# A hybrid decoder layer on eight cores: how many hidden blocks of the MLP are computed tile by tile ahead of the MLP stage

## Chip, cores and metric

The kernel runs on all 8 cores of one Trainium2 chip, each core with its own share of the tokens. The metric is the device time in microseconds of the slowest core.

## The reference, cut to what matters

The layer reads x (1, 2048, 1024) in float32. It is a pre-norm decoder layer: an input projection feeds two groups of attention heads (A: sliding window with sinks; B: a mixture of three dilated windows), their outputs are concatenated and projected, and an MLP with a squared relu follows.

```python
def reference(...):
    h = x
    for layer in range(DEPTH):                       # DEPTH = 1
        hn = rms_norm(h, attn_norm_gain[layer])
        proj = hn @ w_in[layer]
        ...                                          # qk norm, rotary, both attentions
        mix = jnp.concatenate([oa.reshape(b, s, WIDTH_QA), ob.reshape(b, s, WIDTH_B)], axis=-1)
        h = h + mix @ w_out[layer]
        hn = rms_norm(h, mlp_norm_gain[layer])
        h = h + jnp.square(jax.nn.relu(hn @ w_up[layer])) @ w_down[layer]
    return h
```

D_MODEL is 1024 and D_FF is 4096.

## The kernel before, in words

Each core owns 256 query rows, two token tiles of 128, and no core talks to another. There are two stages, each a block of engine programs of its own, with a barrier of all engines between them.

The first stage (split_phase, line 322) does the input projection, both attentions, the output projection and the start of the MLP. Its order is a list written out by schedule (line 216): each engine walks through the same list and emits its own part of each step, so the list sets the order on every engine, and semaphores tie the engines together. All products are done in float32 split in two parts (hi and lo, fp32r), so one product is three matmuls: hi x hi, lo x hi, hi x lo. ScalarE rounds to hi, VectorE subtracts to get lo.

The end of the list (the tail, lines 285 to 314) is what matters here. There "out" is an output projection step of one tile, "h" (VectorE, residual) adds the residual and multiplies with the gain, "turn_h" (line 995) transposes the rows of a tile in two halves of four 128x128 blocks on TensorE, after which ScalarE (line 639) and VectorE (line 846) write the hi and lo parts of the transposed rows, and "up" (first_hidden, line 1092) computes one block of 128 hidden units for the first token tile alone: up_products (line 1117) issues 24 matmuls (lines 1123 to 1125), 8 blocks of the contraction by three parts, with the weights as the stationary operand and the transposed rows as the moving one, into one half of the columns of a bank of up_ps. The list ends (line 313) with

```python
    tail += [out[1][-1], ("h", 1), ("up", 0), ("turn_h", 1, 0), ("turn_h", 1, 1), ("up", 1)]
```

Four pieces of MLP weights are loaded and split in the first stage (EARLY_MLP, line 63): up 0, up 1, down 0, up 2.

The second stage (mlp_phase, line 1138) has one loop over 32 blocks of 128 hidden units, in the order up 0, up 1, down 0, up 2, down 1, up 3, and so on (mlp_order, line 1129). An up step computes the hidden block in up_ps, bank f % 2; ScalarE takes relu (line 1212) and square (line 1214), VectorE splits it (lines 1234 and 1236). A down step multiplies it with its 1024 output columns, for both tiles, in 12 matmuls of 512 columns (line 1274), accumulated over all 32 blocks in proj_ps and s_ps. Weights come through a ring of four staging buffers (SyncE, line 1184), are rounded by ScalarE (line 1202) and split by VectorE (line 1225). For the first two hidden blocks, whose first tile is already done, only the second tile is computed here (128 columns); from the third on both tiles are (256 columns):

```python
                    tiles = [ROW_TILES[1]] if f < 2 else sorted(ROW_TILES)
                    columns = hidden_columns(1) if f < 2 else slice(0, TOK)
```

At the end VectorE scales and adds (line 1249) and SyncE stores. The barrier between the stages shows in the trace under line 335: a drain on each engine's queue, then event semaphores, first on GpSimd's queue.

Of the kernel before, what the change touches and what calls it, by code (L numbers as in the profile page):

```python
# [45 lines left out]
TOK = Q_TILES * P  # L46
# [14 lines left out]
IN_PIECES = 2 + 4 * UNITS  # L61
OUT_PIECES = (HEADS_A + HEADS_B) * HD // P
EARLY_MLP = 4

PIECES_1 = IN_PIECES + OUT_PIECES + EARLY_MLP
X_RING = 3
# [4 lines left out]
ROW_TILES = (10, 9)  # L71
# [6 lines left out]
def wait(eng, sem, count):  # L78

    if count > 0:  # L80
        eng.wait_ge(sem, count)
# [134 lines left out]
def schedule():  # L216
# [72 lines left out]
    out = [[("out", t, m) for m in OUT_ORDER] for t in range(Q_TILES)]  # L289
    keys, mixed = turn_group("k_b", u, 4) + turn_group("k_b", u, 8), [("turn_m", t, 1) for t in range(Q_TILES)]  # L290
    tail = [("norm", GROUP_AT["k_b", u, 8]), ("norm_root", GROUP_AT["k_b", u, 8])]
# [18 lines left out]
        elif k > scored and len(out[1]) > 1:  # L310
            tail.append(out[1].pop(0))
    tail += out[1][:-1] + [("turn_m", 1, 2), ("turn_h", 0, 0), ("turn_h", 0, 1)]
    tail += [out[1][-1], ("h", 1), ("up", 0), ("turn_h", 1, 0), ("turn_h", 1, 1), ("up", 1)]
    return steps + tail


# [5 lines left out]
def split_phase(nc, x, positions, attn_gain, w_in, w_out, mlp_gain, w_up, w_down, head_gains, sinks, far_mask,  # L322
# [7 lines left out]
    FIRST, REST = slice(0, D // 2), slice(D // 2, D)  # L330
    NEAR_W = [r - FAR_W for r in ROW_B]
    steps = schedule()
    use = turn_uses(steps)
    mlp_pieces = mlp_order(w_up.shape[0])
# [776 lines left out]
def hidden_columns(t):  # L1111

    first = P * (ROW_TILES[t] - min(ROW_TILES))
    return slice(first, first + P)


def up_products(nc, out, weights, slot, rows, first_tile, tiles):

    w_hi, w_lo = (t[:, slot, :].rearrange("p (k n) -> p k n", n=P) for t in weights)
    rows_hi, rows_lo = (t[:, first_tile:first_tile + tiles, :, :] for t in rows)  # L1120
    KT = w_hi.shape[1]
    for k in range(KT):
        nc.tensor.matmul(out, w_hi[:, k, :], rows_hi[:, :, k, :], start=(k == 0), stop=False)  # L1123
        nc.tensor.matmul(out, w_hi[:, k, :], rows_lo[:, :, k, :], start=False, stop=False)  # L1124
        ins = nc.tensor.matmul(out, w_lo[:, k, :], rows_hi[:, :, k, :], start=False, stop=(k == KT - 1))  # L1125
    return ins
# [11 lines left out]
def mlp_phase(nc, w_up, w_down, out, w_hi, w_lo, xT_hi, xT_lo, h, acc, up_ps):  # L1138
# [7 lines left out]
    with ExitStack() as ctx:  # L1146
# [30 lines left out]
        @block.sync  # L1177
        def _(sp):
            for n in range(EARLY_MLP, len(order)):
                k = n - EARLY_MLP  # L1180
                kind, f = order[n]

                wait(sp, w_lo_done, k - STAGES_2 + 1)
                sp.dma_start(stage[:, k % STAGES_2, :], w_up[f] if kind == "up" else w_down[f]) \
                    .then_inc(w_landed[k % STAGES_2], 16)
            for t in range(Q_TILES):
                for c in range(OC):
                    sp.wait_ge(y_ready, OC * t + c + 1)
                    cols = slice(512 * c, 512 * (c + 1))
                    sp.dma_start(out[t * P:(t + 1) * P, cols], y[:, t, cols]).then_inc(y_stored, 16)  # L1190
            sp.wait_ge(y_stored, 16 * Q_TILES * OC)

        @block.scalar
        def _(act):
            def round_piece(n):
                if not EARLY_MLP <= n < len(order):
                    return
                k = n - EARLY_MLP

                used(act, n - SLOTS)  # L1200
                act.wait_ge(w_landed[k % STAGES_2], 16 * (k // STAGES_2 + 1))
                nc.scalar.activation(w_hi[:, (IN_PIECES + n) % SLOTS, :], stage[:, k % STAGES_2, :], ACT.Copy) \  # L1202
                    .then_inc(w_hi_done, 1)
# [14 lines left out]
        def _(dve):  # L1218
            def split_piece(n):
                if not EARLY_MLP <= n < len(order):  # L1220
                    return
                k = n - EARLY_MLP
                slot = (IN_PIECES + n) % SLOTS
                dve.wait_ge(w_hi_done, k + 1)
                nc.vector.tensor_tensor(w_lo[:, slot, :], stage[:, k % STAGES_2, :], w_hi[:, slot, :].bitcast(F32),  # L1225
                                        ALU.subtract).then_inc(w_lo_done, 1)
# [25 lines left out]
        @block.tensor  # L1252
        def _(pe):
            for n, (kind, f) in enumerate(order):
                slot = (IN_PIECES + n) % SLOTS
                wait(pe, w_lo_done, n - EARLY_MLP + 1)
                if kind == "up":

                    wait(pe, relu_done, f - 1)

                    tiles = [ROW_TILES[1]] if f < 2 else sorted(ROW_TILES)
                    columns = hidden_columns(1) if f < 2 else slice(0, TOK)
                    ins = up_products(nc, up_ps[:, f % 2, columns], (w_hi, w_lo), slot, (xT_hi, xT_lo), tiles[0], len(tiles))
                    ins.then_inc(up_done, 1)
                else:

                    pe.wait_ge(hid_lo_done, f + 1)
                    hi, lo = hid_hi[:, f % 2, :], hid_lo[:, f % 2, :]
                    for t in range(Q_TILES):
                        tok = hidden_columns(t)  # L1270
                        for stat, w, begins, ends in ((hi, w_hi, f == 0, False), (hi, w_lo, False, False),
                                                      (lo, w_hi, False, f == F - 1)):
                            for c in range(OC):
                                ins = nc.tensor.matmul(acc[t][:, c], stat[:, tok], w[:, slot, 512 * c:512 * (c + 1)],  # L1274
                                                       start=begins, stop=ends)
                        ins.then_inc(rows_done, 1)
# [141 lines left out]
```

## Time and profile before

| what | value |
|---|---|
| time, median of 2 runs | 532.54 us (532.09 to 532.99) |
| the profiled execution | 533.74 us, span of its slowest core 532.0 us |
| spans of the eight cores | 523.4 to 532.0 us |
| TensorE busy (matmul) | 502.6 us, 94% |
| VectorE, ScalarE, GpSimd busy | 60%, 48%, 25% |
| bytes moved by DMA on one core | 57.79 MB, mean 109 GB/s |

The span runs from the first to the last instruction of a core; the time of an execution is a little longer. Times in the rows are microseconds from the start of the span unless marked ns. PE is TensorE's matmul, PEld its weight load, DVE VectorE, ACT ScalarE, POOL GpSimd, SP SyncE; a q behind a name is that engine's instruction queue. PEclk is the granted TensorE clock, 1.00 being 2.4 GHz and 0.50 being 1.2 GHz. The ends of matmuls are modelled, so distances are best taken from start to start.

### The profile page before, as it was taken

The numbers are of one execution on the slowest core, as the hardware profiler recorded it, in microseconds if no ns is written. First come the engines' busy times: TensorE is split into PE (matmuls) and PEld (weight loads), VectorE is DVE, ScalarE is ACT, GpSimd is POOL, SyncE is SP. The second block draws the span as 40 slices with busy tenths as digits, with TensorE's granted clock in tenths as the row PEclk, the third lists the DMA queues.
The fourth block names the chain that finished last, engine by engine and source line by source line (L and its number), as shares of the span: only waits on it lengthen the run. The fifth ranks groups of instructions, "written<-read, shape, count | busy, mean of one in ns | idle before, by whom it ended". The sixth has DMA issues, their size and how long they took to land. (4 is left out here: it accounts for less than half of the span.)

```text
span 532.0 us, 9745 instructions; the slowest of 8 cores (523.4 to 532.0 us)
## 1 busy us (share of the span) xinstructions
PE 502.6 (94%) x3695; PEld 471.9 (89%) x3695; DVE 316.8 (60%) x646; ACT 256.0 (48%) x480; POOL 131.0 (25%) x260
## 2 busy tenths in 40 slices
PE   4959999989999899999999999999999999999996
PEld 4958898989999899999999788898988989989985
DVE  2575658577446773477856675636555555555553
ACT  3756844535336263355544444254454454454450
POOL 2112389580732715335314300000000000000000
PEclk9887999999999999999999999999999999999999
DMA  6473502111002110022221121066566665566532
GB/s 203 143 244 111 212 2 79 53 69 41 1 1 81 41 41 1 0 81 80 80 81 41 48 111 41 1 235 189 176 194 193 167 196 189 175 190 195 173 106 79
DMA packets 17470, 57.79 MB, mean 109 GB/s; under 512 B 2832, under 2 KB 2832, under 8 KB 17424
## 3 DMA queue, kind: packets, MB, share of 16 engines
q1 hardware_dynamic: 17424, 57.17, 34.0%
q8 instruction: 30, 0.49, 0.4%
q14 instruction: 16, 0.13, 0.1%
HBM read 56.11 MB, written 1.05 MB: 107 GB/s over the span
## 5 line engine op out<-in xcount | busy, mean ns | idle before, releaser
L1016 PE MATMUL proj_ps<-w_hi,xT_hi 128*128 128x256 f32 x456 | 134.7, 295 | 1.7 <-DVE w_lo L829 1.5
L1018 PE MATMUL proj_ps<-w_hi,xT_lo 128*128 128x256 f32 x456 | 130.0, 285 | 0.0
L1017 PE MATMUL proj_ps<-w_lo,xT_hi 128*128 128x256 f32 x456 | 130.0, 285 | 0.0
L1225 DVE TENSOR_TENSOR w_lo<-w_stage,w_hi 128x1024 fp32r<-128x1024 f32 x60 | 73.5, 1225 | 31.0 <-ACT w_hi L1202 31.0
L1016 PEld LDWEIGHTS proj_ps<-w_hi,xT_hi 128*128 128x128 f32 x456 | 88.4, 194 | 3.1 <-DVE w_lo L829 2.5
L1017 PEld LDWEIGHTS proj_ps<-w_lo,xT_hi 128*128 128x128 f32 x456 | 88.5, 194 | 0.3
L1018 PEld LDWEIGHTS proj_ps<-w_hi,xT_lo 128*128 128x128 f32 x456 | 88.2, 193 | 0.0
L1202 ACT ACTIVATE w_hi<-w_stage 128x1024 fp32r<-128x1024 f32 x60 | 63.1, 1052 | 29.6 <-PE s_ps L1274 29.5
L1123 PE MATMUL up_ps<-xT_hi,w_hi 128*128 128x256 f32 (+1 forms) x272 | 76.6, 282 | 0.5 <-PEq L335 0.3
L1125 PE MATMUL up_ps<-xT_hi,w_lo 128*128 128x256 f32 (+1 forms) x272 | 76.5, 281 | 0.0
L1124 PE MATMUL up_ps<-xT_lo,w_hi 128*128 128x256 f32 (+1 forms) x272 | 76.5, 281 | 0.0
L977 PE MATMUL t_ps<-ident,probs 128*128 128x128 f32 x304 | 49.3, 286 | 14.7 <-DMA probs<-x_in 12.6
L1123 PEld LDWEIGHTS up_ps<-xT_hi,w_hi 128*128 128x128 f32 x272 | 51.8, 191 | 2.3 <-issue 1.0
L977 PEld LDWEIGHTS t_ps<-ident,probs 128*128 128x128 f32 x304 | 37.5, 155 | 17.8 <-DMA probs<-x_in 13.3
L1124 PEld LDWEIGHTS up_ps<-xT_lo,w_hi 128*128 128x128 f32 x272 | 51.8, 190 | 1.2
L1125 PEld LDWEIGHTS up_ps<-xT_hi,w_lo 128*128 128x128 f32 x272 | 51.9, 191 | 0.0
L656 ACT ACTIVATE own_rows<-proj_ps,x_inv 128x128 f32<-128x128 f32 (+1 forms) x57 | 21.8, 382 | 58.2 <-PE proj_ps L1018 56.7
L726 POOL TENSOR_TENSOR w_stage<-w_stage,attn_gains 128x1024 f32<-128x1024 f32 (+1 forms) x18 | 32.8, 1838 | 34.4 <-DMA w_stage<-w_in_in 34.4
L1212 ACT ACTIVATE relu<-up_ps 128x256 f32<-128x256 f32 x32 | 12.4, 386 | 57.6 <-PE up_ps L1125 57.6
L1066 PEld LDWEIGHTS up_ps<-v_b,probsT 128*128 128x128 f32 x304 | 38.5, 192 | 1.5 <-DVE probsT L932 0.9
L1066 PE MATMUL up_ps<-v_b,probsT 128*128 128x64 f32 x304 | 39.2, 266 | 0.5 <-DVE probsT L932 0.5
L1234 DVE CAST hidden_hi<-hidden 128x256 fp32r<-128x256 f32 x32 | 9.4, 294 | 50.0 <-ACT hidden L1214 50.0
(127 smaller groups left out, 904.3 us busy)
## 6 DMA issues: line engine op xcount, KB each, us to landing
w_stage<-w_up_in SPq DMA_DIRECT2D x32, 512.0 KB, 4.2
w_stage<-w_down_in SPq DMA_DIRECT2D x32, 512.0 KB, 4.6
w_stage<-w_in_in SPq DMA_DIRECT2D x16, 512.0 KB, 3.4
probs<-x_in SPq DMA_DIRECT2D x10, 512.0 KB, 6.8
w_stage<-w_out_in SPq DMA_DIRECT2D x8, 512.0 KB, 3.8
w_stage<-w_in_in SPq DMA_DIRECT2D x4, 256.0 KB, 6.6
own_rows<-x_in SPq DMA_DIRECT2D x2, 512.0 KB, 3.7
layer_out<-y SPq DMA_DIRECT2D x4, 256.0 KB, 2.1
```

The source lines that it names most:

```text
L656: nc.scalar.activation(raw[:, first:first + width, :], proj_ps[:, c % 2, 0:width * HD].rearrange("p (h d) -> p h d", d=HD), ACT.Copy, scal ...
L726: nc.gpsimd.tensor_tensor(blocks, blocks, by, ALU.mult).then_inc(w_scaled, 1)
L977: ins = nc.tensor.transpose(t_ps[:, tu % 2, k, :], rows[:, (first + k) * P:(first + k + 1) * P], ident[:])
L1016: nc.tensor.matmul(out, xT_hi[:, t, k, :], hi[:, :, k, :], start=(k == 0), stop=False)
L1017: nc.tensor.matmul(out, xT_hi[:, t, k, :], lo[:, :, k, :], start=False, stop=False)
L1018: ins = nc.tensor.matmul(out, xT_lo[:, t, k, :], hi[:, :, k, :], start=False, stop=(k == KT - 1))
L1066: ins = nc.tensor.matmul(o_ps[:, gi % 2, 0:HD], pT[:, p_slot[gi, k], b * P:(b + 1) * P], v, start=(k + b == 0), stop=(k == len(groups) - 1 ...
L1123: nc.tensor.matmul(out, w_hi[:, k, :], rows_hi[:, :, k, :], start=(k == 0), stop=False)
L1124: nc.tensor.matmul(out, w_hi[:, k, :], rows_lo[:, :, k, :], start=False, stop=False)
L1125: ins = nc.tensor.matmul(out, w_lo[:, k, :], rows_hi[:, :, k, :], start=False, stop=(k == KT - 1))
L1202: nc.scalar.activation(w_hi[:, (IN_PIECES + n) % SLOTS, :], stage[:, k % STAGES_2, :], ACT.Copy) \
L1225: nc.vector.tensor_tensor(w_lo[:, slot, :], stage[:, k % STAGES_2, :], w_hi[:, slot, :].bitcast(F32), ALU.subtract).then_inc(w_lo_done, 1)
```

## The change

Only the first hidden block is computed for the first token tile ahead of the barrier. The second is no longer in the tail of the first stage; it is computed in the second stage, for both tiles at once. The number of such early blocks becomes a constant, used in both places.

```diff
 EARLY_MLP = 4
+EARLY_UPS = 1
...
     tail += out[1][:-1] + [("turn_m", 1, 2), ("turn_h", 0, 0), ("turn_h", 0, 1)]
-    tail += [out[1][-1], ("h", 1), ("up", 0), ("turn_h", 1, 0), ("turn_h", 1, 1), ("up", 1)]
+    tail += [out[1][-1], ("h", 1)] + [("up", f) for f in range(EARLY_UPS)] + [("turn_h", 1, 0), ("turn_h", 1, 1)]
     return steps + tail
...
-                    tiles = [ROW_TILES[1]] if f < 2 else sorted(ROW_TILES)
-                    columns = hidden_columns(1) if f < 2 else slice(0, TOK)
+                    tiles = [ROW_TILES[1]] if f < EARLY_UPS else sorted(ROW_TILES)
+                    columns = hidden_columns(1) if f < EARLY_UPS else slice(0, TOK)
                     ins = up_products(nc, up_ps[:, f % 2, columns], (w_hi, w_lo), slot, (xT_hi, xT_lo), tiles[0], len(tiles))
```

## Rows read from the trace of the kernel before

**Rows 1.** The page: the span, and each engine's busy time.

```profile
span 532.0 us, 9745 instructions; the slowest of 8 cores (523.4 to 532.0 us)
...
PE 502.6 (94%) x3695; PEld 471.9 (89%) x3695; DVE 316.8 (60%) x646; ACT 256.0 (48%) x480; POOL 131.0 (25%) x260
```

**Rows 2.** The cores: longest and shortest span, with the granted clock.

```profile
core 1: 532.0 us, clock 0.983
...
core 6: 523.4 us, clock 0.995
```

**Rows 3.** Windows of core 1: its start and the MLP stage (columns named on top).

```profile
core 1: us, PE busy (x) PEld busy (x) DVE busy (x) ACT busy (x) POOL busy (x), PEclk, DMA share, GB/s
...
0.00:50.00 50.00, 35.37 (x244) 34.54 (x245) 26.10 (x61) 26.77 (x51) 11.33 (x20) 0.83 0.60 186
...
346.00:526.00 180.00, 179.70 (x1150) 162.66 (x1149) 96.76 (x126) 88.25 (x128) 0.00 (x0) 1.00 0.57 176
```

**Rows 4.** TensorE's waits, core 1 (us in total, times, longest).

```profile
PE up_ps L1123 <- PEq L335: 0.3, 1, 0.3
```

**Rows 5.** TensorE's timeline, core 1, 342 to 358 us (start, duration, instruction).

```profile
342.77 1.06 PE L977 MATMUL t_ps<-ident,probs 128*128 128x128 f32 x8
343.58 0.31 PE L1123 MATMUL up_ps<-xT_hi,w_hi 128*128 128x128 f32 x1
...
346.76 0.30 PE L1123 MATMUL up_ps<-xT_hi,w_hi 128*128 128x128 f32 x1 [0.30 <-PEq L335]
...
352.14 0.68 PE L1274 MATMUL proj_ps<-w_hi,hidden_hi 128*128 128x512 f32 x2
...
354.99 0.28 PE L1123 MATMUL up_ps<-xT_hi,w_hi 128*128 128x256 f32 x1
...
357.86 0.63 PE L1274 MATMUL proj_ps<-w_hi,hidden_hi 128*128 128x512 f32 x2
```

**Rows 6.** The barrier on core 1: duration in ns, first and last start.

```profile
L335 POOLq EVENT_SEMAPHORE  x2: 17/17/17, 346.5 to 346.6; - x2
L335 ACTq DRAIN  x1: 681/681/681, 343.9 to 343.9; - x1
L335 PEldq DRAIN  x1: 2173/2173/2173, 344.3 to 344.3; - x1
L335 DVEq DRAIN  x1: 836/836/836, 344.6 to 344.6; - x1
```

**Rows 7.** ScalarE's and VectorE's timelines around the barrier, core 1.

```profile
343.43 1.09 ACT L639 ACTIVATE xT_hi<-t_ps 128x512 fp32r<-128x512 f32 x2 [4.35 <-PE t_ps L977]
344.06 1.29 DVE L846 TENSOR_TENSOR xT_lo<-t_ps,xT_hi 128x512 fp32r<-128x512 f32 x2 [1.60 <-ACT xT_hi L639]
...
350.65 1.06 ACT L1202 ACTIVATE w_hi<-w_stage 128x1024 fp32r<-128x1024 f32 x1 [0.15 <-DMA w_stage<-w_down_in]
...
350.85 0.43 DVE L1236 TENSOR_TENSOR hidden_lo<-hidden,hidden_hi 128x256 fp32r<-128x256 f32 x1
```

**Rows 8.** The chain that ended last, core 1: half of the first down projection.

```profile
353.75 1.40 PE s_ps L1274 x6
```

**Rows 9.** TensorE's pauses near the start, and windows behind them: cores 4, 0, 6.

```profile
9.09 0.66 PE L977 MATMUL t_ps<-ident,probs 128*128 128x128 f32 x4 [2.27 <-DMA probs<-x_in]
11.04 0.66 PE L977 MATMUL t_ps<-ident,probs 128*128 128x128 f32 x4 [1.28 <-DMA probs<-x_in]
12.00:13.00 1.00, 1.00 (x7) 1.00 (x7) 0.64 (x2) 1.00 (x3) 0.40 (x1) 0.50 1.04 344
...
35.90 1.17 PE L977 MATMUL t_ps<-ident,probs 128*128 128x128 f32 x8 [3.10 <-DMA probs<-x_in]
36.00:41.00 5.00, 5.00 (x31) 5.00 (x32) 3.43 (x14) 3.46 (x6) 1.99 (x2) 0.66 1.04 320
...
34.64 1.09 PE L977 MATMUL t_ps<-ident,probs 128*128 128x128 f32 x8 [2.22 <-DMA probs<-x_in]
36.00:41.00 5.00, 5.00 (x45) 5.00 (x44) 4.63 (x12) 3.69 (x7) 3.32 (x2) 1.00 1.01 302
```

## The prediction

> **What bounds the kernel now.** I read the page first: over the slowest core's span of 532.0 us TensorE is busy 94% of the time, every other engine at most 60% [rows 1]. Then the cores: the spans differ by 8.6 us, and the longer ones have the lower granted clock [rows 2]. The windows of core 1 say where: in the first 50 us TensorE is busy for 35 us at a granted clock of 0.83, in the MLP stage (from 346 us) for 179.70 of 180 us at clock 1.00 [rows 3]. So the spread of the cores is made before the place of the change, and behind that place TensorE works almost without a pause. A microsecond by which TensorE enters the MLP stage earlier or later is a microsecond at the end, on every core. That leaves one small place to look at, the seam between the two stages. The only wait there is 0.3 us, released by the barrier (line 335) [rows 4].
>
> **What TensorE does at the seam, before.** The timeline of TensorE [rows 5] shows 8 transposes of the second token tile from 342.77 to 343.83, then the 24 matmuls of the second hidden block for the first tile (the last part of the tail of the schedule) from 343.58 on, the barrier, and from 346.76 the MLP stage: two times 24 matmuls 128 columns wide, which last until the first down projection at 352.14. That is 5.38 us for 48, so 2.69 us for 24 (0.112 us each). The third hidden block, 256 columns wide, takes from 354.99 to 357.86: 2.87 us for 24 (0.120 us each).
>
> **Step 1, the removed block.** 24 matmuls and 24 weight loads go from the tail: 2.69 us of TensorE. Nothing but the barrier comes after them in their block, so the question is what the barrier waits for next. The barrier's records [rows 6] answer: TensorE's drain ends last, at 344.3 + 2.173 = 346.47; GpSimd's release follows at 346.5 and TensorE starts at 346.76, 0.29 us after the drain. VectorE's drain ends at 344.6 + 0.836 = 345.44 and ScalarE's at 343.9 + 0.681 = 344.58. They are late for a reason that the change doesn't touch: ScalarE rounds the transposed rows of the second tile from 343.43, and VectorE subtracts from 344.06 to 345.35 [rows 7]. These need the transposes, which stand ahead of the removed block and keep their time. So the removed block has been the cover for this conversion, and with it gone VectorE's end at 345.35 is the next to be late. The release moves from 346.47 to 345.44, by 1.03 us, and TensorE restarts at about 345.73 after a pause of some 1.9 us (from 343.83). Of the 2.69 us taken out, 1.66 come back as this pause.
>
> Bounds of this step: the drains' starts are given to 0.1 us, so 1.03 may be 0.93 to 1.13. If the way through the barrier takes longer when VectorE is last, there is no row for that; I allow another 0.29 us, a second passage as long as the one that is seen, so at least 0.93 - 0.29 = 0.64 us is won. The other end is that the pause disappears wholly, 2.69; the VectorE row excludes it as far as it can be read, and I keep it only as the far end of the range. I take 1.03, the value of the rows nearest to it.
>
> **Step 2, the wider block.** In the MLP stage the second hidden block now has 24 matmuls of 256 columns in place of 24 of 128: 2.87 in place of 2.69 us, +0.18 us on the path. Both forms have rows in this same stage and order (loads in turn with matmuls), so no bound beyond their rounding, some 0.05 us, is needed.
>
> **Step 3, what moves along.** The barrier also holds SyncE and ScalarE: the first four loads of MLP weights, the squares of the rows and the start of everything else in that stage move 1.03 us earlier with it. Cost nothing, with the cover: the first of these pieces is rounded at 350.65 and is used by the second down projection at 357.86, with 7 us between. The first down projection waits for the first hidden block, whose last part is written from 350.85 for 0.43 us, so until 351.28; TensorE arrives at 352.14, 0.86 us of room [rows 7]. After the change TensorE arrives there 0.85 us earlier and the hidden block 1.03 us earlier, so the room grows to 1.04 us. The weights of the second block are asked for by no new wait: all four early pieces were split before the barrier. The wait of the third hidden block is for the first one's relu, some 5 us old by then. No wait is added in the program; the one that gets longer, TensorE at the barrier, has only the MLP stage behind it.
>
> **Sum.** -1.03 + 0.18 = -0.85 us. The profiled execution took 533.74 us, 1.74 more than its span; it would come to 532.9. The median of the timed runs, 532.54, lies 1.20 below the profiled one, and the same shift gives 532.54 - 0.85 = 531.7 us. The two timed runs lie 0.9 us apart (532.09 and 532.99), as much as the effect, and about 2%, 10.7 us, is what a measurement can tell from no change here. So this is no measurable change by time, with a sign that only the trace can show.
>
> **A rule against it.** The rows show 0.112 us from one 128-column matmul to the next and 0.120 us for 256 columns [rows 5], nearly the same. The Trainium skill, in "TensorE: Matmul & The Clock Gate", section "Back-to-back issue gap", gives for isolated matmuls at the full clock 134 cycles for 128 and 262 for 256 columns, and says of streams with a weight load before each that the load counts too and the formula falls short at few columns. By the cycles alone, an estimate from that page, the wider block would cost 24 x 128 cycles at 2.4 GHz = 1.28 us more than the narrow one, not 0.18, and the sum would be +0.25 us, slower. The trace bears out the sentence on streams and not the isolated cycles.
>
> **Rivals.**
> (a) Nothing is won: the release stays where it was, since something else reaches the barrier at 346.4 or the loads delay the first MLP blocks. For it: the entry to the MLP stage has four loads at once, and the first down projection has only 0.86 us of room. Against it: the drains of all engines are in the records and none ends between 345.44 and 346.47; the MLP stage shows no wait of TensorE. It would give 532.5 + 0.18 = 532.7 at worst. Chance 6%.
> (b) Slower, the clock: TensorE's new pause of 1.9 us lets its clock fall from its level of 2.4 to that of 1.2 GHz in the first MLP blocks. What speaks for it: on core 4 a pause of 2.27 us, four transposes and a pause of 1.28 us were followed by a clock of 0.50; on core 0 a pause of 3.10 us was [rows 9]. Against it: on core 6 a pause of 2.22 us between stretches of full work left the clock at 1.00 [rows 9], and ahead of the new pause TensorE is busy for long. Its price: from 36 to 41 us core 0 did 31 matmuls and core 6 45, so it lost 14/45 of 5 us = 1.56 us. That would give -0.85 + 1.56 = +0.7, so 533.2 us. It decides from the point where the fall costs more than 0.85 us, about half of that stretch. Chance 4%.
> (c) Slower, the columns: a matmul costs by its columns. The down projections take 1.40 us for six of 512 columns [rows 8], 0.233 each, which by proportion is 0.117 for 256 and 0.058 for 128. The first agrees with its row and the second doesn't (0.112), so the narrow ones pay for something else, most likely the weight load between them. If the narrow block cost 24 x 0.058 = 1.40 us, step 2 would be +1.40 and the sum +0.4: 532.9 us. Chance 1%, since the narrow form was timed directly.
> (d) The whole 2.69 us is won less 0.18: 530.0 us. It needs the conversion of the second tile to be no condition of the barrier. Chance 2%.
> That the change doesn't do what it says I leave at nothing: the constant is 1, the tail then holds one early block, and the MLP stage takes 128 columns for the first block alone.
>
> **How the numbers follow.** The forecast of -0.85 us has 87%: 531.7 us. Its own range is -0.4 (-0.64 + 0.18 + 0.05) to -1.0 (-1.13 + 0.18 - 0.05), widened by the scatter of whole runs, about 1 us either way, which comes from the first 50 us. With (d) at the lower end and (a), (b) and (c) at the upper one I give 530.0 to 533.4. All cases lie far inside 10.7 us, so faster by over 2% has 1%, slower by over 2% 1% and within 2% 98%.
>
> **What would show it.** In the profile after: no matmul of the hidden block between the transposes and the barrier, a single pause of TensorE of 1.7 to 2.1 us there, and VectorE's drain as the last to end, 0.3 us before the restart. The granted clock stays 1.00 through it. 24 matmuls of 128 columns and then 24 of 256, with 5.56 us from the restart to the first down projection (5.38 before). From the transposes of the second tile to that projection 8.5 us in place of 9.37 (342.77 to 352.14). The page counts 24 matmuls fewer. Step 1 is wrong if TensorE restarts later than 0.5 us after VectorE's last subtraction; step 2 if the block of 256 columns takes over 3.0 us; step 3 if TensorE waits at the first or second down projection. The prediction as a whole is wrong if the distance of 9.37 us shrinks by less than 0.5 or by more than 1.3 us.

## The result, and the profile after

The changed kernel is slower: 1.0053 times the time of before (95% interval 1.0037 to 1.0070), about 2.8 us on 532.6, so about 535.4. The median of all its executions, 536.19 us, also holds executions in which a die was slowed whatever the kernel; the ratio leaves them out. The prediction was 531.7 us, with a range up to 533.4. The profiled execution took 534.46 us, with a span of 532.7 us.

The page of the changed kernel, its slowest core: the span, the engines, and the granted clock in 40 slices.

```profile
span 532.7 us, 9695 instructions; the slowest of 8 cores (524.4 to 532.7 us)
...
PE 503.4 (94%) x3671; PEld 472.5 (89%) x3671; DVE 316.8 (59%) x646; ACT 256.4 (48%) x480; POOL 130.7 (25%) x260
...
PEclk8898999999999999999999999989999999999999
```

24 matmuls are gone (3671 for 3695), and yet TensorE is busy 0.8 us longer [rows 1]. The two pages are of different cores, so the 0.8 us alone says little, but the line of the clock points to a place: an 8 stands in the 27th slice, at the seam. The kernel before has this there, nines all the way behind the start:

```profile
PEclk9887999999999999999999999999999999999999
```

The barrier of that core (core 7), duration in ns, then first and last start (line numbers are one higher than before):

```profile
L336 POOLq EVENT_SEMAPHORE  x2: 17/17/17, 343.9 to 344.0; - x2
...
L336 PEldq DRAIN  x1: 1358/1358/1358, 341.0 to 341.0; - x1
L336 ACTq DRAIN  x1: 681/681/681, 342.3 to 342.3; - x1
L336 DVEq DRAIN  x1: 839/839/839, 343.0 to 343.0; - x1
```

TensorE's drain now ends at 342.4 and VectorE's last, at 343.8; the release follows at once. In [rows 6] it was the other way round. TensorE's timeline on the same core:

```profile
341.21 1.06 PE L978 MATMUL t_ps<-ident,probs 128*128 128x128 f32 x8
344.12 0.30 PE L1124 MATMUL up_ps<-xT_hi,w_hi 128*128 128x128 f32 x1 [1.85 <-PEq L336]
344.26 0.28 PE L1125 MATMUL up_ps<-xT_lo,w_hi 128*128 128x128 f32 x1
...
345.33 0.41 PE L1126 MATMUL up_ps<-xT_hi,w_lo 128*128 128x128 f32 x1
345.54 0.41 PE L1124 MATMUL up_ps<-xT_hi,w_hi 128*128 128x128 f32 x1
...
349.06 0.41 PE L1125 MATMUL up_ps<-xT_lo,w_hi 128*128 128x256 f32 x1
349.28 0.41 PE L1126 MATMUL up_ps<-xT_hi,w_lo 128*128 128x256 f32 x1
...
352.91 0.63 PE L1275 MATMUL proj_ps<-w_hi,hidden_hi 128*128 128x512 f32 x2
```

Up to 344.12 all is as forecast: from the transposes to the restart 2.91 us (3.99 in [rows 5]), with an open pause of 1.85 us. Then the distance from one matmul to the next goes from 0.112 to 0.213 us, in the narrow block and in the wide one alike (0.22). The windows of core 7 show the granted clock, the third column from the right:

```profile
342.00:344.00 2.00, 0.27 (x3) 0.04 (x1) 1.29 (x2) 0.96 (x2) 0.00 (x0) 1.00 0.00 0
344.00:345.00 1.00, 0.88 (x7) 0.91 (x7) 0.00 (x0) 0.90 (x1) 0.00 (x0) 0.86 0.00 0
345.00:348.00 3.00, 3.00 (x16) 3.00 (x16) 0.00 (x0) 1.30 (x4) 0.00 (x0) 0.50 0.55 105
348.00:351.00 3.00, 3.00 (x16) 3.00 (x16) 0.72 (x2) 1.34 (x3) 0.00 (x0) 0.50 1.02 412
351.00:352.00 1.00, 1.00 (x8) 1.00 (x8) 0.45 (x1) 0.52 (x1) 0.00 (x0) 0.73 1.04 426
352.00:355.00 3.00, 3.00 (x18) 2.60 (x18) 1.57 (x4) 1.76 (x3) 0.00 (x0) 1.00 0.47 120
```

The clock is still 1.00 in the pause, falls to the level of 1.2 GHz some 0.6 us after the restart, and comes back at about 351.5. The shares missing from 1.00 add up to 2 x (0.14 + 6 x 0.50 + 0.27) = 6.8 us at half the clock. From the transposes to the first down projection it is 11.70 us instead of 9.37. Core 1 of the same execution, TensorE's timeline, is what the forecast meant:

```profile
337.72 1.06 PE L978 MATMUL t_ps<-ident,probs 128*128 128x128 f32 x8
340.63 0.30 PE L1124 MATMUL up_ps<-xT_hi,w_hi 128*128 128x128 f32 x1 [1.85 <-PEq L336]
346.25 0.63 PE L1275 MATMUL proj_ps<-w_hi,hidden_hi 128*128 128x512 f32 x2
```

8.53 us, with the same pause and the clock at 1.00. Over the eight cores this distance is 8.53 on two, 10.04 on one (3.4 us low) and 11.61 to 11.70 on five (6.8 us low); before, it is 9.37 or 9.38 on all eight. So there is a gain of 0.85 us on each core and, on most of them, a price of up to 3.2 us behind it.

### The profile page after: what moved, and what is told of

It is laid out like the page before. It is cut to its first block and busy times, and to the rows that moved or that the text cites. A ratio compares the mean times of both kernels' runs of the same rounds, so it can differ in the third digit from the quotient of the medians.

```text
span 532.7 us, 9695 instructions; the slowest of 8 cores (524.4 to 532.7 us)
## 1 busy us (share of the span) xinstructions
PE 503.4 (94%) x3671; PEld 472.5 (89%) x3671; DVE 316.8 (59%) x646; ACT 256.4 (48%) x480; POOL 130.7 (25%) x260
```

## The experiments

Theory C is the clock: the pause opened at the barrier lets it fall. Theory W is that the wider block, or entering the stage sooner, costs. L, in a later run, is that the low stretch has nothing to do with the width of the matmuls behind the pause. M is that the start scatters the time. Edits are shown against the changed kernel.

**The changed kernel again**, as the yardstick.

> The changed kernel as it is, as the yardstick on this chip. Theory C (clock): TensorE's pause of 1.85 us at the barrier lets its granted clock fall to 0.50 in the first MLP blocks on most cores, for 3 to 7 us; there the distance from the last transposes to the first down projection is 10.0 to 11.7 us, on the others 8.5 us (before: 9.37 on all). Time about 1.005 of before. Theory W (the wider block, or the earlier start of the MLP stage, costs): the same time; the distance long on all cores, whatever the clock. Theory M (scatter of the first 50 us): 1.000.

Measured: 1.0052 (1.0032 to 1.0071). Low clock behind the restart on seven of eight cores, for 6.8 us on six (distance 11.63 to 11.71) and 10.2 us on one (13.12); on the eighth 8.53. One core stayed low for longer than the 3 to 7 us expected. M is out, and which cores are hit changes from run to run.

**The wide block, with the pause covered.**

```diff
-... [("turn_h", 1, 0), ("turn_h", 1, 1)]
+... [("turn_h", 1, 0), ("turn_h", 1, 1)] + [("up", 1)]
```

> The second hidden block of the first tile is computed ahead of the barrier as before AND again in the wide block of the MLP stage (its early result is not used). So the wide block stands without the pause. C: granted clock 1.00 on every core from 335 to 360 us, distance 9.37 + 0.18 = 9.55 us on all eight, time +0.2 us, 1.000 of before. W: a time as of the changed kernel, 1.005.

Measured: 1.0001 (0.9985 to 1.0018), no low clock behind the restart on any core, distance 9.61 to 9.63 (9.55 expected). Core 0, TensorE's restart, then windows:

```profile
343.30 0.30 PE L1124 MATMUL up_ps<-xT_hi,w_hi 128*128 128x128 f32 x1 [0.30 <-PEq L336]
...
339.00:342.00 3.00, 3.00 (x30) 3.00 (x29) 1.29 (x2) 1.09 (x2) 0.00 (x0) 1.00 0.02 5
...
343.00:349.00 6.00, 5.70 (x50) 5.73 (x50) 0.97 (x3) 4.05 (x7) 0.00 (x0) 1.00 0.77 186
```

The first half of W falls: the wide block alone costs a quarter of a microsecond. The edit adds only the work that covers the pause, but with it the restart comes 1.08 us later, as before the change; whether entering the stage sooner costs is left to the next run.

**The pause filled with useless work.** first_hidden and up_products get an argument ks, the blocks of the contraction to do:

```diff
-... [("turn_h", 1, 0), ("turn_h", 1, 1)]
+... [("turn_h", 1, 0), ("turn_h", 1, 1)] + [("up", 1, range(4))]
...
-    for k in range(KT):
+    for k in ks:
```

> The changed kernel with 12 matmuls (half of the second hidden block for the first tile, the result not used) behind the transposes of the second tile: they keep TensorE busy for 1.34 us of the pause, and end before VectorE's last subtraction. C: the pause shrinks from 1.85 to about 0.5 us, the clock stays 1.00 on all cores, the release stays where VectorE puts it, distance 8.53 us on all eight, time 0.85 us under before (0.998). W: still about 1.005. A theory that these matmuls delay the release: distance over 8.6 us.

Measured: 0.9976 (0.9961 to 0.9991), a pause of 0.56 us. Adding useless work to the changed kernel makes it faster, and faster than before. The stage is entered as early as in the changed kernel (2.91 to 2.92 us after the transposes), so the second half of W falls too. But one part of the expectation missed: the distance is 8.52 to 8.54 on five cores, 10.08 on one, 11.61 and 11.63 on two. Core 0 of this kernel, windows:

```profile
338.00:340.00 2.00, 1.68 (x15) 1.72 (x16) 0.00 (x0) 1.71 (x3) 0.00 (x0) 1.00 0.40 57
340.00:346.00 6.00, 6.00 (x31) 6.00 (x31) 1.84 (x3) 2.34 (x5) 0.00 (x0) 0.51 0.88 329
```

and core 6, windows (restart at 342.26):

```profile
340.00:343.00 3.00, 2.44 (x23) 2.33 (x21) 1.29 (x2) 1.85 (x3) 0.00 (x0) 1.00 0.00 0
343.00:349.00 6.00, 6.00 (x48) 5.82 (x48) 0.75 (x3) 3.34 (x8) 0.00 (x0) 1.00 0.94 325
```

The same program, the same pause, and in 6 us 31 matmuls on one core against 48 on the other, the last of the 48 already the longer ones of the down projection. Here the clock fell nearly 2 us after the restart (338.32), with TensorE already at work again.

**The filler made useful.** The accumulation of the second block is split: k 0 to 3 of the first tile ahead of the barrier, the rest behind it.

```diff
+                    if f == 1:
+                        up_products(nc, up_ps[:, 1, hidden_columns(1)], (w_hi, w_lo), slot, (xT_hi, xT_lo), ROW_TILES[1], 1, range(4), False)
+                    ks = range(4 if f == 1 else 0, 8)
-                    ins = up_products(..., tiles[0], len(tiles))
+                    ins = up_products(..., tiles[0], len(tiles), ks)
```

The last argument, False, lets the second tile's first matmul begin without the start flag.

> The filler made useful: half of the contraction of the second hidden block (k 0 to 3) is accumulated for the first tile ahead of the barrier, behind the transposes; in the MLP stage k 0 to 3 follow for the second tile alone (12 narrow matmuls) and k 4 to 7 for both (12 wide ones). C: clock 1.00, distance 2.91 + 2.69 + 1.34 + 1.44 = 8.4 us on all cores, time 0.9 to 1.0 us under before (0.998), a hair under the filler. W: between before and the changed kernel (1.002), as half of the wide block is left.

Measured: distance 8.43 to 8.45 on all eight cores, no low clock, but 1.0006 (0.9986 to 1.0025) where 0.998 was expected. The mean over the cores is 0.8 us under before, near the expectation; the slowest core, set in the first 50 us, is not. The time of this kernel alone settles nothing.

**The pause alone.** Nothing is removed from the kernel before; the second early block only stands ahead of the transposes (EARLY_UPS = 2 in the changed code does this).

```diff
-EARLY_UPS = 1
+EARLY_UPS = 2
```

> The kernel before with one move: the second hidden block of the first tile stands ahead of the transposes of the second tile, not behind them. Both blocks stay narrow and nothing is taken out, but the pause of 1.85 us at the barrier stands open. Distance from the transposes to the first down projection where the clock holds: 2.91 + 5.38 = 8.29 us, and the transposes 2.69 us later. C: the clock falls to 0.50 on most cores as in the changed kernel; the mean core 1.6 us (2.69 - 1.08) plus some 2.7 us for the clock over before, the slowest some 5.5, ratio about 1.010. W: no low clock, 1.6 us, ratio 1.003.

Measured: 1.0124 (1.0074 to 1.0175), from only two executions of this kernel. The clock fell on all eight cores, for 10.2 us on four and 13.7 us on four; distance 11.17 to 13.07 against the 8.29 worked out for full clock, which no core showed. Core 4, windows:

```profile
343.00:346.00 3.00, 1.15 (x11) 0.94 (x10) 1.29 (x2) 1.18 (x3) 0.00 (x0) 1.00 0.00 0
346.00:359.00 13.00, 13.00 (x55) 12.42 (x56) 3.53 (x6) 5.59 (x10) 0.00 (x0) 0.50 0.58 202
```

So the pause does it without the change's other parts. It does more harm here, where both blocks behind it are narrow.

**No early block.**

```diff
-EARLY_UPS = 1
+EARLY_UPS = 0
```

> No hidden block at all ahead of the barrier. The transposes of the second tile then wait openly for the residual and gain on VectorE (two pauses of some 1.5 and 0.8 us), the pause at the barrier follows, and both first blocks are wide. C: the clock falls on all eight cores, earlier than in the changed kernel, so that part of it is over by the first down projection; slowest core 3 to 4 us over before, ratio 1.006 to 1.008. W (the wide block costs 2.8 us each): twice the loss of the changed kernel, 1.010.

Measured: 1.0021 (1.0000 to 1.0041), less than expected. The clock fell on all eight cores, as forecast, but only for 3.4 to 6.8 us, and part of that lies in the waits, where it costs nothing. I had also not counted that, without the first block ahead of the transposes, these come sooner: on core 1 the restart comes 5.42 us after the output projection's last matmul starts (340.23 to 345.65), where before it was 7.32 us (339.44 to 346.76).

**A shorter filler** (range(2), 6 matmuls).

> The changed kernel with 6 unused matmuls in the pause instead of 12, so a pause of about 1.2 us. If the length of the pause sets how many cores fall: between the filler of 12 (3 of 8 cores in its profile, mean core 0.6 us under before) and none (7 of 8, 1.8 us over): mean core some 0.5 us over before, ratio 1.001 to 1.004. If any pause above some point does it alike: as the changed kernel, 1.005. Distance 8.53 us where the clock holds.

Measured: 1.0019 (0.9988 to 1.0049), a pause of 1.23 us. Low clock on four of eight cores: 3.4 us on one, 6.8 us on three. The count lies between those of the longer filler and of none, as the first of the two expectations has it; the time is too uncertain to tell them apart.

**A longer shared block** (range(5), 15 matmuls).

> The shared block with five of eight parts (15 matmuls) ahead of the barrier; in the MLP stage 15 narrow and 9 wide ones. TensorE then ends within 0.2 us of VectorE, the pause is about 0.3 us as before. Distance 2.91 + 2.69 + 1.68 + 1.08 = 8.36 us on all cores, no low clock behind the barrier, mean core 1.0 us under before, ratio 0.998. If TensorE's drain ends after VectorE's, the distance grows by what it is later.

Measured: 0.9984 (0.9965 to 1.0003), a pause of 0.30 us, no low clock, distance 8.48 to 8.50. That is 0.13 us more than expected: TensorE's drain ends 0.08 us after VectorE's here, which is the case that the last sentence of the expectation allowed for, and the other 0.05 us lie behind the restart.

**Wide blocks behind the open pause.**

```diff
-                    tiles = [ROW_TILES[1]] if f < EARLY_UPS else sorted(ROW_TILES)
-                    columns = hidden_columns(1) if f < EARLY_UPS else slice(0, TOK)
+                    tiles = [ROW_TILES[1]] if f < 0 else sorted(ROW_TILES)
+                    columns = hidden_columns(1) if f < 0 else slice(0, TOK)
```

> The changed kernel up to the restart, the pause of 1.85 us included. In the MLP stage the first block too is computed for both tiles (256 columns), though its first tile is done already (the early result is not used). So the pause is the same and only the width of what runs behind it differs. The price of a fall would then depend on that width: low clock 10.2 to 13.7 us behind the pause where two narrow blocks follow, 6.8 where a narrow and a wide one do; with two wide ones 3.4 us and a distance of 8.53 + 0.18 + some 1.6 = 10.3 us on the cores where it falls, 8.7 on the others, mean core about 0.5 us over before, ratio 1.002. Theory L (the low stretch has nothing to do with the width): 6.8 us low, distance 11.8, ratio 1.006, a little over the changed kernel.

Measured: 1.0022 (0.9999 to 1.0044). On seven cores low for 3.4 us, distance 10.12 to 10.23; on one 8.74. Core 0, windows:

```profile
341.00:344.00 3.00, 1.48 (x14) 1.24 (x12) 1.40 (x3) 1.09 (x2) 0.00 (x0) 1.00 0.00 0
344.00:348.00 4.00, 3.67 (x18) 3.70 (x19) 0.00 (x0) 2.19 (x4) 0.00 (x0) 0.59 0.62 221
348.00:352.00 4.00, 4.00 (x33) 3.96 (x33) 1.93 (x3) 1.90 (x4) 0.00 (x0) 0.99 0.77 304
```

Theory L falls. Up to the restart nothing differs from the changed kernel. The pause still lets the clock fall on most cores, but with twice the columns per matmul behind it the stay at half clock was 3.4 us in place of 6.8. More useless work seems to take less time, 1.0022 against 1.0052, but these two intervals overlap; what is clear of noise is the stay, 3.4 us on all seven cores that were hit.

**The early work interleaved**, against the changed kernel; the second stage shares the second block as above, from k = 1 or 2 on.

```diff
-    tail += [out[1][-1], ("h", 1)] + [("up", f) for f in range(EARLY_UPS)] + [("turn_h", 1, 0), ("turn_h", 1, 1)]
+    tail += [out[1][-1], ("h", 1), ("up", 0, range(3)), ("turn_h", 1, 0), ("up", 0, range(3, 5)), ("turn_h", 1, 1)]
+    tail += [("up", 0, range(5, 8)), ("up", 1, range(1))]
```

> The early work spread over the waits of the seam. Behind the residual step TensorE does 9 of the 24 matmuls of the first hidden block (first tile), the transposes of the second tile's first half, 6 more matmuls, the second half's transposes, the last 9, and 3 of the second block (k 0, shared as before). The transposes thus come 1.5 and 0.9 us earlier, since the first block no longer stands ahead of them, and VectorE's last subtraction with them; the release comes 1.9 us earlier than before. In the MLP stage 24 narrow, 3 narrow and 21 wide matmuls: +0.16. Sum -1.7 us on every core if the clock holds (pause some 0.4 us), ratio 0.997. If the clock falls on a few cores: 0.998 to 1.000.

Measured: 0.9960 (0.9936 to 0.9984). Core 0, TensorE's timeline:

```profile
339.02 0.30 PE L1125 MATMUL up_ps<-xT_hi,w_hi 128*128 128x128 f32 x1 [0.23 <-DVE xT_lo L848]
...
340.14 0.66 PE L979 MATMUL t_ps<-ident,probs 128*128 128x128 f32 x4
...
341.47 0.66 PE L979 MATMUL t_ps<-ident,probs 128*128 128x128 f32 x4
...
343.82 0.30 PE L1125 MATMUL up_ps<-xT_hi,w_hi 128*128 128x128 f32 x1 [0.40 <-PEq L337]
...
349.41 0.63 PE L1279 MATMUL proj_ps<-w_hi,hidden_hi 128*128 128x512 f32 x2
```

From the first early matmul to the first down projection it takes 10.39 us; before, it was 12.08 (340.06 to 352.14). That is 1.69 less, with a pause of 0.40 us and no low clock on any core. This version beats both kernels.

With one part more, six matmuls of the second block:

> The same with 6 matmuls of the second block ahead of the barrier, so that TensorE works until VectorE's drain: pause 0.3 us, the release at most 0.1 us later, 6 narrow and 18 wide ones behind it (+0.13). Sum -1.7 us, no low clock on any core, ratio 0.9965.

Measured: 0.9967 (0.9946 to 0.9989), no low clock, 10.61 us on core 3 (337.09 to 347.70). That is 1.47 less than before, where 1.7 was expected: TensorE is the last at the barrier again, by 0.2 us.

**The account.** From each execution that enters a ratio I took the mean span of its eight cores, and the time at half clock as 2 x (1 - mean clock) x span; both are set against before on the same chip. "Seam" is the change of the distance at full clock, read from the profiles (for the pause alone it is worked out: 2.69 us for the moved block, less 1.08).

| kernel | seam, us | time at half clock | seam + half of it | mean core, measured |
|---|---|---|---|---|
| changed, again | -0.85 | +4.3 | +1.3 | +1.3 |
| wide, covered | +0.24 | -0.2 | +0.2 | +0.2 |
| filler 12 | -0.85 | +0.5 | -0.6 | -0.6 |
| filler 6 | -0.85 | +1.8 | 0.0 | -0.1 |
| shared 12 | -0.94 | +0.1 | -0.9 | -0.8 |
| shared 15 | -0.88 | -0.3 | -1.0 | -1.2 |
| pause alone | +1.61 | +10.8 | +7.0 | +6.9 |
| wide first | -0.63 | +2.3 | +0.5 | +0.2 |
| interleaved | -1.69 | -0.3 | -1.9 | -1.7 |
| interleaved, 6 | -1.47 | -0.1 | -1.5 | -1.3 |

Two terms, the seam and half of the time at half clock, account for every row within 0.4 us. The one kernel left out is that without early blocks, whose low time lies partly in waits. The slowest core takes more than the mean: 3.0 us over before for the changed kernel (533.5 against 530.4 us, means of the slowest span), 1.3 for the mean core. In both of its profiles the slowest core is one that was hit. Where all eight were hit, with the pause alone, the slowest core took no more than the mean (6.3 and 6.9 us).

## Why the prediction was wrong

The step that failed is the sum's tacit one: that the granted clock stays at 1.00 through the new pause, which the prediction listed as what the profile would show. It stood as rival (b), with a chance of 4% and 1.56 us, and it is what happened, on six of eight cores, at up to 3.2 us (11.70 - 8.53), and in the second profile on seven, at up to 4.6 us (13.12 - 8.53).

- *Step 1, the removed block*: right. The pause is 1.85 us (1.9 forecast), VectorE's drain is last, and the restart comes 2.91 us after the transposes in place of 3.99: 1.08 us won, 1.03 forecast, inside the bounds.
- *Step 2, the wider block*: the sign and nearly the size were right. From restart to first down projection 5.62 us on core 1 (5.56 forecast, 5.38 before), so +0.24 for +0.18. The estimate from the isolated cycles of the Trainium skill ("TensorE: Matmul & The Clock Gate", "Back-to-back issue gap") was +1.28. The covered wide block, with a distance of 9.61 to 9.63 us and 1.0001, excludes that, and rival (c) with it.
- *Step 3, what moves along*: right. The waits of TensorE at the seam are those of before, but for the longer one at the barrier; none is at a down projection.
- *Rival (b), its chance*: a pause of 2.22 us between stretches of full work had left the clock alone [rows 9], and full work ahead of the new pause of 1.9 us was taken for protection. One harmless case is no bound, and the trace of before had more to show at that place. Core 5 paused there for longer than core 0 did (3.10 us), also between stretches of full work, and kept its clock:

```profile
37.17 1.09 PE L977 MATMUL t_ps<-ident,probs 128*128 128x128 f32 x8 [3.16 <-DMA probs<-x_in]
...
38.00:43.00 5.00, 5.00 (x45) 5.00 (x44) 4.54 (x15) 3.70 (x7) 2.43 (x2) 1.00 0.91 303
```

  So two nearly equal pauses went two ways, and neither the length nor the full work around it said which. The runs show the same: 0.56 us was enough on three cores of eight with the filler, while 1.85 us did nothing on three of 16 in the changed kernel.
- *Rival (b), its price*: the rows that I priced it by had 1.7 us of clock lost in 5 us (granted 0.66), so 3.4 us at half clock. At the seam it was 6.8 us. The wide-first run points to what the difference hangs on: narrow matmuls ran behind this pause, while behind that of core 0 they had 256 columns. The condition that decides, a price above 0.85 us, was named and was met.
- *The range*: it was closed at the price of 1.56 us, though nothing in the rows bounded how long the clock stays low, and the scatter of 1 us, which the forecast's own range had, was not added to this case. With 3.2 us the case comes to 534.9, and with the scatter the end lies at 535.9, over the 535.4 that was measured.

The removed block had two jobs. Its 24 matmuls hid 1.66 us of the conversion by doing half of a hidden block, which the forecast saw, and they kept TensorE at work up to the barrier, which it weighed as rival (b) and far too low.

## What to carry to other kernels

Before taking covering work out of a matmul-bound kernel, price the pause that it leaves twice: once as time, and once as a possible stretch at half clock behind it, on every core, with a chance that is not small even for a pause of a microsecond. A pause that can't be removed is best filled with work that is needed anyway, in pieces cut to the waits; if there is none, even useless matmuls paid here. And what runs right behind a pause matters: here wide matmuls got the clock back sooner than narrow ones.

## What the runs showed of the hardware

- A short pause is enough, sometimes. In the profiles, cores with a low clock behind the restart by the length of the pause: 0.30 us, none of 32 (before, wide covered, shared 15, interleaved 6); 0.40 us, none of 8; 0.56 us, 3 of 16 (filler 12 and shared 12); 1.23 us, 4 of 8; 1.85 us, 20 of 24 in the changed kernel twice and wide first, and 8 of 8 with the block moved ahead. The kernel without early blocks, 8 of 8 at 1.69 us, is left out, as two more waits stand just ahead of that pause. The Trainium skill, in "TensorE: Matmul & The Clock Gate", section "Why this matters for your kernels", warns of pauses in mid-kernel because they bring the clock down, and puts the harmful length above every pause opened here; the traces decide otherwise. What sets, for one and the same pause, whether a core is hit stays open.
- The fall need not come in the pause. It came 0.6 us after the restart on core 7 of the changed kernel and 1.8 us after it on core 0 with the filler (granted 0.57 from 340 to 341 us). On core 3 of the changed kernel's second profile it came inside the pause, 0.3 us ahead of the restart at 343.65 (granted 0.69 from 343 to 344), and on core 2 of the first only 2.7 us after it.
- At 1.2 GHz a matmul of 128 and one of 256 columns both took 0.213 us from start to start; at 2.4 GHz 0.112 and 0.119. A fall costs the narrow one 0.101 and the wide one 0.094 us, nearly the same for half the work.
- The stay at half clock depended on what ran: 3.4 us with two wide blocks behind the pause (seven cores), 6.8 us with a narrow and a wide one (eleven cores of the changed kernel in its two profiles; 3.4 on one, 10.2 on one), 10.2 or 13.7 us with two narrow ones (eight cores). Without early blocks, two wide ones again, it was 3.4 us on the three cores where the clock fell behind the restart, and 6.8 us, 2.0 to 2.9 of them ahead of it, on the other five.
- It also went with the time of the fall. In the changed kernel the one core that stayed low for 10.2 us fell 0.3 us ahead of the restart, the eleven with 6.8 us fell 0.3 to 1.8 us behind it, and the one with 3.4 us fell 2.7 us behind it, when its narrow block was just over. The fillers give the same order: 6.8 us after falls at 1.0 to 1.8 us, 3.4 us after falls at 2.0 and 2.4. This fits the account by width, as a later fall meets more of the wide block; no run separates the two. The core with the late fall (core 2 of the first profile, restart at 338.75), windows:

```profile
341.00:342.00 1.00, 1.00 (x9) 1.00 (x9) 0.00 (x0) 0.34 (x1) 0.00 (x0) 0.74 0.95 377
342.00:345.00 3.00, 3.00 (x16) 3.00 (x16) 1.47 (x3) 1.52 (x3) 0.00 (x0) 0.52 0.93 378
```
